# Attention products with the exponentials as the stationary operand, and token-major attention gates, in a hybrid encoder layer

## What was changed

The exponentials become the stationary operand of the value products, 128 keys by 128 queries for one head. The moving operand is the value tile of a key head with a column of ones beside it, 65 columns, so output and sum come out with tokens on the partitions. VectorE adds the sink, takes the reciprocal, and multiplies each head's 64 columns by reciprocal and gate. The gates `ag` are therefore computed token-major, as 34 tiles of up to 128 tokens by 512 channels in place of 40 of 128 channels by 416 tokens. The gated output is transposed back by TensorE, four transposes per item, and copied by ScalarE. The sample streams form two items of 32 queries in place of four of 16. The early merge gates are one Tanh each, computed up to four blocks ahead. All four pool groups stand among the gates.

```diff
-NG_GATES = 3
+GATES_BESIDE = {3: 3, 2: 2, 1: 1, 0: 0.8}
+AHEAD = 4
...
+    gates = [(h, t) for h in range(2) for t in range(NT + 1)]
     n_taken = 0
-    for kind, a in pool_parts(0, NG_GATES * NCH):
-        if pool_step(kind, a, lambda: bk.rot(0, 8)):
+
+    def agates(upto):
+        nonlocal n_taken
+        while n_taken < min(upto, len(gates)):
+            h, t = gates[n_taken]
+            step("ag", h, t, banks=[bk.rot(0, 8)], blocks=[("ag", 4 * h + k, 0) for k in range(4)])
             n_taken += 1
-            while gates and (40 - len(gates)) * n_pool < n_taken * 40:
-                gate(*gates.pop(0))
-    for g in gates:
-        gate(*g)
-
-
-    items = [(t, 0, kb) for t in range(NT) for kb in range(2)]
-    for n in range(4):
-        items.insert(2 * EARLY_TILES + 2 + 5 * n, (NT, n // 2, n % 2))
-    n_first = 2 * EARLY_TILES
+
+    due = 0.0
+    for kind, a in pool_parts():
+        pool_step(kind, a)
+        if kind == "pu":
+            due += GATES_BESIDE[a[1]] / 2
+            agates(int(due))
+    agates(len(gates))
+    step("early")
+
+
+    items = [(t, kb) for t in range(NT) for kb in range(2)]
+    for n in range(2):
+        items.insert(2 * EARLY_TILES + 4 + 9 * n, (NT, n))
+    n_first = 2 * EARLY_TILES + 1
...
+    def gates_of(jb):
+        return [("gm1", (jb, c, w)) for c in range(EARLY) for w in range(2)]
+
+    def branches_of(jb):
+        return [("br1", (jb, c, w)) for c in range(EARLY) for w in range(2)]
+
+    first = []
+    ahead = [p for jb in range(AHEAD) for p in gates_of(jb)]
+    late = list(LATE_VALUES)
+    for n, p in enumerate(ahead):
+        first.append(p)
+        if late and (n + 1) * len(LATE_VALUES) >= (len(LATE_VALUES) - len(late) + 1) * len(ahead):
+            first.append(("v", (late.pop(0),)))
+    later = []
+    for jb in range(8):
+        later += branches_of(jb)
+        if jb + AHEAD < 8:
+            later += gates_of(jb + AHEAD)
+    later += [("fin", a) for a in fins[:FINS_EARLY]]
...
+    def turned(item):
+        step("tr", *item, banks=[dense_bank()])
...
+        if n:
+            turned(items[n - 1])
         od = [bk.use(2), bk.use(3)]
         step("pv", *item, banks=od)
         step("norm", *item, banks=od)
...
+        aT = qm
+        mT = ga[:, :, :].rearrange("p t c -> p (t c)")[:, 0:NCH * 8 * CH].rearrange("p (c b n) -> p c b n", c=NCH, b=8)
...
+        vv = carve(2244).bitcast(BF16).rearrange("p (t g c) -> p t g c", t=NT + 1, g=4)
...
-                elif kind == "norm":
-                    t, sq, kb = a
-                    q0, nq = item_shape(t, sq)
-                    b, u = banks[1]
-                    n_n += 1
+                    e.activation(out=praw[0:nk, n % 2, :, 0:W], in_=pb01[0:nk, :, 0:W], func=AF.Exp, scale=0.125).then_inc(sc_gone, 1)
+                elif kind == "tr":
+                    t, kb = a
+                    b, u = banks[0]
                     e.wait_ge(filled[b], u)
-                    if n_n > 2:
-                        e.wait_ge(ain, n_n - 2)
-                    ds = dsb[:, n_n % 2, 0:4 * nq]
-                    e.activation(out=ds, in_=pb[b][:, 0:4 * nq], func=AF.Ln).then_inc(emptied[b], 1)
-                    e.wait_ge(emptied[b], u)
-                    e.activation(out=ds, in_=ds, func=AF.Exp, scale=-1.0).then_inc(rd_done, 1)
+                    e.activation(out=aT[:, kb * 4:(kb + 1) * 4, tile_cols(t)], in_=pb[b][:, :].bitcast(BF16)[:, 0:512].rearrange("p (r q) -> p r q", r=4)[:, :, 0:rows(t)], func=AF.Copy).then_inc(emptied[b], 1)
...
-                elif kind == "th":
-                    jb, = a
-                    e.wait_ge(*gone(("gm1", jb, EARLY - 1, 1)))
-                    e.activation(out=z1, in_=z1, func=AF.Ln, bias=1.0).then_inc(ln_done, 1)
-                    if jb >= 2:
-                        e.wait_ge(*gone(("br1", jb - 2, EARLY - 1, 1)))
-                    e.wait_ge(ln_done, jb + 1)
-                    e.activation(out=th1[:, jb % 2, :, :], in_=z1, func=AF.Exp, scale=-1.0).then_inc(th_done, 1)
...
-                    e.activation(out=z1[:, 2 * c + w, :], in_=pb[b][:, 0:CH], func=AF.Exp, scale=-1.0).then_inc(emptied[b], 1)
+                    e.activation(out=th1[:, jb % AHEAD, 2 * c + w, :], in_=pb[b][:, 0:CH], func=AF.Tanh, scale=0.5).then_inc(emptied[b], 1)
...
                 elif kind == "norm":
-                    t, sq, kb = a
-                    q0, nq = item_shape(t, sq)
-                    b, u = banks[0]
+                    t, kb = a
+                    m = rows(t)
                     n_n += 1
-                    ds = dsb[:, n_n % 2, 0:4 * nq]
+                    i = n_n % 2
+                    if n_n == 1:
+                        e.wait_ge(esink_done, 1)
+                        e.wait_ge(*gone(("ag", 1, NT)))
+                    for b, u in banks:
+                        e.wait_ge(filled[b], u)
+                    e.tensor_tensor(out=den[0:m, i, 0, :].rearrange("p (f r) -> p f r", f=2), in0=pb23[0:m, :, :, 64],
+                                    in1=es_t[0:m, kb * 8:(kb + 1) * 8].rearrange("p (f r) -> p f r", f=2), op=ALU.add).then_inc(den_done, 1)
+                    e.wait_ge(den_done, n_n)
+                    e.reciprocal(out=den[0:m, i, 1, :], in_=den[0:m, i, 0, :]).then_inc(rd_done, 1)
                     e.wait_ge(rd_done, n_n)
-                    e.tensor_tensor(out=ds, in0=pb[b][:, 0:4 * nq], in1=ds, op=ALU.mult).then_inc(emptied[b], 1)
-                    e.wait_ge(emptied[b], u)
-                    if n_n == 1:
-                        e.wait_ge(*gone(("gate", "ag", 7, NCH - 1)))
-                    gs = ga[:, kb * 4:(kb + 1) * 4, q0:q0 + nq]
-                    e.tensor_tensor(out=gs, in0=ds.rearrange("p (r q) -> p r q", r=4), in1=gs, op=ALU.mult).then_inc(ain, 1)
+                    for hf in range(2):
+                        b, u = banks[hf]
+                        for r in range(4):
+                            gs = ga[0:m, t, kb * 512 + r * 128 + hf * 64:kb * 512 + r * 128 + hf * 64 + 64]
+                            ins = e.scalar_tensor_tensor(out=gs, in0=pb23[0:m, hf, r, 0:64], scalar=den[0:m, i, 1, hf * 4 + r:hf * 4 + r + 1], in1=gs, op0=ALU.mult, op1=ALU.mult)
+                        ins.then_inc(emptied[b], 1)
...
-                    e.tensor_tensor(out=tt[:, n_m % 2, w, :], in0=pb[b][:, 0:CH], in1=th1[:, jb % 2, 2 * c + w, :], op=ALU.mult).then_inc(emptied[b], 1)
+                    e.scalar_tensor_tensor(out=tt[:, n_m % 2, w, :], in0=th1[:, jb % AHEAD, 2 * c + w, :], scalar=1.0, in1=pb[b][:, 0:CH], op0=ALU.add, op1=ALU.mult).then_inc(emptied[b], 1)
...
+                elif kind == "ag":
+                    h, t = a
+                    b, u = banks[0]
+                    weights(blocks)
+                    if u > 1:
+                        e.wait_ge(emptied[b], u - 1)
+                    for kc in range(8):
+                        wg = ring[:, number[blocks[kc // 2]] % RING, (kc % 2) * 512:(kc % 2 + 1) * 512]
+                        ins = e.matmul(pb[b][0:rows(t), :], lhsT=hT[:, kc, tile_cols(t)], rhs=wg, start=(kc == 0), stop=(kc == 7))
                     ins.then_inc(filled[b], 1)
...
                     for hf in range(2):
-                        e.matmul(pb[bd][hf * 64:(hf + 1) * 64, 0:W].rearrange("p (r q) -> p r q", r=4), lhsT=ones_bf[:, :],
-                                 rhs=esr[:, kb, hf, :].unsqueeze(2).to_broadcast([128, 4, nq]), start=True, stop=False)
-                    kts = [kt for kt in range(2) if a + (kt,) in n_score]
-                    for kt in kts:
-                        n = n_score[a + (kt,)]
-                        e.wait_ge(pt_full, n)
-                        first, last = kt == kts[0], kt == kts[-1]
-                        nk = key_tile(t, sq, kb, kt, 0)[2]
-                        for hf in range(2):
-                            kk, v_, nk = key_tile(t, sq, kb, kt, hf)
-                            ins = e.matmul(pb[bo][hf * 64:(hf + 1) * 64, 0:W], lhsT=v_, rhs=pt[0:nk, n % 4, hf, 0:W], start=first, stop=last)
-                        if last:
-                            ins.then_inc(filled[bo], 1)
-                        for hf in range(2):
-                            ins = e.matmul(pb[bd][hf * 64:(hf + 1) * 64, 0:W], lhsT=ones_bf[0:nk, :], rhs=pt[0:nk, n % 4, hf, 0:W], start=False, stop=last)
-                        if last:
-                            ins.then_inc(filled[bd], 1)
+                        for r in range(4):
+                            for kt, n, i in parts:
+                                nk = score_shape(t, kt)[0]
+                                c0 = (i * 4 + r) * m
+                                ins = e.matmul(pb23[0:m, hf, r, 0:65], lhsT=pt[0:nk, n % 4, hf, c0:c0 + m], rhs=value_tiles(t, 2 * kb + hf, kt)[i],
+                                               start=((kt, n, i) == parts[0]), stop=((kt, n, i) == parts[-1]))
+                        ins.then_inc(filled[banks[hf][0]], 1)
+                elif kind == "tr":
```

(121 more changed lines are left out.)

236 lines of the change are left out of this document (111 added, 125 removed).

## The computation

```python
h = rmsnorm(x, norm_gain); z = h @ w_in            # 1024 -> [q|k|v|ag|pu|pg|ma|mp], 6656 columns
q, k = rmsnorm(q, q_gain), rmsnorm(k, k_gain)      # 16 query heads, 4 key heads, 64 wide
# attention, window of 128 in chunks of 64
logits = q.k * 64**-0.5 + bias
m = max(logits, s); p = exp(logits - m)
denom = sum(p) + exp(s - m)                        # s: a sink per head
attn_o = (p / denom) @ v
# pooling: trailing means over 2, 4, 8, 16 tokens on 4 channel groups
pool_o = ((mean_w(pu) - pu) @ pool_w[g]) * pool_scale
a = (attn_o * silu(ag)) @ w_attn_br
p = (pool_o * silu(pg)) @ w_pool_br
y = x + (sigmoid(ma) * a + sigmoid(mp) * p) @ w_out
```

## Where the time went without the edit

| | before |
|---|---|
| time, median of 3 runs (lowest to highest) | 704.33 us (703.27 to 705.47) |
| span of the profiled execution, slowest core | 701.9 us |
| spans of all 8 cores | 696.9 to 701.9 us |
| TensorE matmul busy (share of the span) | 655.3 us (93%) |
| VectorE busy | 295.5 us (42%) |
| ScalarE busy | 336.5 us (48%) |
| GpSimd busy | 172.4 us (25%) |
| mean granted TensorE clock, by core | 0.993 to 1.000 |

### Profiler output for the unedited kernel

How to read it: one execution, slowest core, us unless ns; L and a number is a source line. 1 busy time by engine, 2 the same in 40 slices (tenths; PEclk the granted TensorE clock), 3 DMA queues, 4 the chain that set the end, 5 groups by cost and what they waited for, 6 DMA issues and landing times.

```text
span 701.9 us, 12264 instructions; the slowest of 8 cores (696.9 to 701.9 us)
## 1 busy us (share of the span) xinstructions
PE 655.3 (93%) x3868; PEld 344.5 (49%) x3868; DVE 295.5 (42%) x466; ACT 336.5 (48%) x596; POOL 172.4 (25%) x235
## 2 busy tenths in 40 slices
PE   3898899899999899988879999999999999999998
PEld 1554454355555455543334444444455555555554
DVE  3476643400013354448985545455632222222243
ACT  4577879833333233358777877766511111111100
POOL 4000020000037865320011222222313232333300
PEclk9999999899999999999999999999999999999999
DMA  8999894222311323130026344534489867554463
GB/s 196 235 249 102 144 183 61 31 29 33 45 17 16 46 31 46 21 55 1 1 31 132 50 72 61 78 53 68 60 163 200 192 140 147 111 118 67 69 178 147
DMA packets 36559, 64.62 MB, mean 92 GB/s; under 512 B 3697, under 2 KB 18225, under 8 KB 36498
## 3 DMA queue, kind: packets, MB, share of 16 engines
q0 software_dynamic: 17840, 31.79, 31.4%
q1 hardware_dynamic: 18656, 32.05, 17.1%
q10 hardware_dynamic: 2, 0.00, 0.0%
HBM read 83.44 MB, written 12.64 MB: 137 GB/s over the span
## 4 chain that ended last, share of the span: by engine, by line
PE 71%; ACT 9%; issue 7%; DMA 5%; POOL 5%; DVE 3%; ACTq 0%; SPq 0%; DVEq 0%; POOLq 0%
PE psum L998 60%; DMA ring<-wts 4%; PE psum L1075 2%; ACT arena L762 2%; PE psum L1105 2%; PE psum L1109 2%; ACT ga L706 2%; ACT ga L731 1%; POOL arena L666 1%; PE psum L1095 1%; DMA gp<-x 1%; PE psum L1052 1%; POOL arena L670 1%; PE psum L1127 1%; POOL arena L674 1%
## 5 line engine op out<-in xcount | busy, mean ns | idle before, releaser
L998 PE MATMUL psum<-hT,ring 128*128 128x416 bf16 x2000 | 376.3, 342 | 4.2 <-DVE hT L843 2.1
L998 PEld LDWEIGHTS psum<-hT,ring 128*128 128x128 bf16 x2000 | 193.0, 98 | 166.4 <-issue 21.6
L617 POOL DMA_DIRECT2D ring<-wts x118 | 64.4, 548 | 284.1 <-PE psum L998 260.5
L821 ACT ACTIVATE arena<-psum 128x416 bf16<-128x416 f32 x48 | 24.8, 518 | 122.3 <-PE psum L998 122.3
L966 DVE SCALAR_TENSOR_TENSOR arena<-arena,psum 128x416 f32<-128x416 bf16 x48 | 28.2, 588 | 109.4 <-PE psum L998 109.4
L762 ACT ACTIVATE arena<-psum 128x1024 bf16<-128x1024 f32 (+1 forms) x70 | 65.4, 934 | 15.7 <-PE psum L1075 15.2
L896 DVE TENSOR_TENSOR arena<-arena 128x1024 bf16<-128x1024 bf16 (+1 forms) x70 | 45.3, 649 | 49.2 <-ACT arena L762 37.6
L998 PE MATMUL psum<-ga,ring 128*128 128x416 bf16 x320 | 62.9, 339 | 1.2 <-DMA ring<-wts 1.2
L998 PE MATMUL psum<-gp,ring 128*128 128x416 bf16 x320 | 62.9, 339 | 0.0
L998 PE MATMUL psum<-qm,ring 128*128 128x416 bf16 x320 | 58.4, 339 | 0.0
L924 DVE TENSOR_TENSOR arena<-arena 128x860 f32<-128x860 f32 (+1 forms) x20 | 21.4, 1071 | 76.4 <-ACT arena L786 70.0
(11 more groups left out here) (84 smaller groups left out, 625.0 us busy)
## 6 DMA issues: line engine op xcount, KB each, us to landing
ring<-wts POOLq DMA_DIRECT2D x118, 256.0 KB, 4.5
gp<-x SPq DMA_DIRECT2D x16, 512.0 KB, 18.6
yT<-arena SPq DMA_DIRECT2D x28, 208.0 KB, 2.2
arena<-xT SPq DMA_DIRECT2D x6, 832.0 KB, 6.3
scr<-ga SPq DMA_DIRECT2D x1, 3072.0 KB, 33.5
arena<-scr SPq DMA_DIRECT2D x4, 512.0 KB, 6.4
pw_sb<-xT SPq DMA_DIRECT2D x6, 208.0 KB, 4.4
xrx<-xT SPq DMA_DIRECT2D x6, 208.0 KB, 5.4
```

The lines of the kernel that those rows point to most:

```text
L617: e.dma_start(out=ring[:, i % RING, :], in_=wts[STORED.index((typ, j))]).then_inc(w_in[i % RING], 16)
L821: e.activation(out=th[:, n_m % 2, w, :], in_=pb[b][:, 0:CH], func=AF.Tanh, scale=0.5).then_inc(emptied[b], 1)
L998: ins = e.matmul(pb[b][:, 0:CH], lhsT=wb[:, kc, :], rhs=src[:, kc, cols(c)], start=(kc == 0), stop=(kc == 7))
```

## On the chip

Change in run time: +3.4%.

The kernel after takes 728.25 us (median of 4 runs, 726.04 to 730.31) against 704.56 us before (703.27 to 705.47). The ratio is 1.0345, with a 95% interval of 1.0317 to 1.0372: slower by about 24 us. The profiled execution has a span of 727.7 us on its slowest core, against 701.9 us. The times given are medians of all runs of a kernel; the ratios leave out the few runs in which one die had a lower granted clock, and without these no median moves by more than 1 us.

A forecast was written before the change was run, and what follows sets the result against it. TensorE was taken to bound the attention stretch, stopping mostly for ScalarE. Savings of 9, 9, 4 and 1 us against costs of 11, 2.6 and 1 gave about -8 to -9 us: 695 us, range 681 to 709.

The forecast's parts named there:

- token-major gates would cost 2.6 us: Gates ag: streaming 34 x 8 x 512 columns instead of 40 x 8 x 416 takes 58.9 against 56.3 us.
- The value products: Attention items: sixteen 65-column products at 55 ns, 0.88 us against 1.20, so 30 full items give back about 9 us.
- ScalarE: Attention stretch: ScalarE loses passes and gains 34 copies, so 9 of the score products' 13.3 us wait come back.
- the rival: Attention items: load and product in series, then VectorE's ten small operations hold things back; 715 us, slower given 0.18.
- the four transposes of each item: Attention output: four added TensorE transposes per item with a small gap, 34 x 0.32 = 11 us more.
- The end of pooling: Where pooling ends: a TensorE bubble costing perhaps 1 us.
- Fewer changes of tile shape: Beside the value products: fewer shape changes and two sample items fewer give back another 4 us.
- The prediction's way to slower: Attention items: serial weight loads and VectorE's small operations make the time 715 us; chance of slower 0.18.
- Its first half: Value products: 65 columns cannot hide the weight load, so both run in series at about 0.1 us, 1.6 us an item.
- Its second half: Attention items: VectorE's ten small operations per item, 0.21 us each, hold back the banks and the transposes.

The follow-up runs named there:

- the second edit: Seven late value tiles follow the first seven early merge gates one to one, against the run with the second half's gate weights in their own space; 704.21 us.

## Looking back

### Why the prediction was wrong

The prediction was 695 us with a range of 681 to 709, 75% for faster; the kernel took 728.25 us, slower by 3.4%.

**The step that failed: token-major gates would cost 2.6 us.** For the gates `ag`, 34 tiles in place of 40, the sum priced only the columns that TensorE streams (58.9 against 56.3 us), and it took the order of the loads for unchanged. The real cost was in the ring, the eight slots through which all weight blocks pass. A token-major gate tile reads four blocks at once and all four come back at the same moment, after 17 tiles, so the next blocks are asked for too late: TensorE stood for 7.8 us where the second half of the gates begins and for 7.1 us where the merge gates begin. Seven value tiles (products that compute v), spread over the first attention items, held two more slots and cost a third wait of 4.5 us. This is the main cause of the outcome. With the second half's weights in a space of their own the kernel took 714.37 us, and with the value tiles moved forward as well 704.21 us, ratio 1.0001 to the kernel before: 24.0 us, as much as the loss. On the slowest core, where the spans differ by 26.7 us, 18.5 us of this are the waits themselves, about 6 us the half clock right behind them, and about 3 us a half clock behind smaller stops that the second edit also took away (the last two are estimates from the timelines).

**The clock was left out.** The prediction counted every product at full pace. The kernel after had mean granted clocks of 0.974 to 0.981, against 0.993 to 1.000, because each long stop was followed by a stretch at 1.2 GHz: eight gate products took 3.26 us in place of 1.89 after the first wait, and after the third wait, of 4.5 us, two groups of eight took 2.93 and 2.19 us in place of 1.57 each. So a stop cost more than its length. The clock fell behind smaller stops as well: behind waits of 1.3 us for ScalarE and 0.9 us for VectorE, eight products took 2.75 us in place of 1.57. With the value tiles moved and the weight waits gone the clock was 0.993 to 0.995.

**The value products: right in direction, too small.** The prediction took 55 ns for each product of 65 columns, the pace of a transpose, and 9 us in all. The trace has 31 ns, so an item's products fell from 1.20 to 0.49 us, 30 x 0.71 = 21 us. That this lies on the path was shown by issuing forty products per item instead of sixteen, so that they last 1.20 us again: 27.6 us came on top, against a kernel with all three weight waits taken away. The term was mis-sized by 12 us, in the kernel's favour, so it hid a part of what the sum had left out.

**ScalarE: the mechanism held.** The prediction took back 9 of the 13.3 us that score products wait for ScalarE; the trace shows 6.6 back. ScalarE is busy for 289.0 us in place of 336.5. Exp and Tanh alternate in the new attention stretch, with one table load ahead of them and none between, 1.28 us:

```profile
L782 ACT ACT_TABLE_LOAD x1 | 1.3, 1283 | 0.0
```

This agrees with the Trainium skill, "ScalarE: Activation LUTs", section "Table sets: the hidden batching unit", which has exp and tanh in one set.

**VectorE: named as part of the rival, missing from the sum.** The prediction gave the four transposes of each item 11 us in all, with a small gap each. Their own work is 34 items at about 0.3 us, but they also waited 10.1 us for the scaled output, since adding the sink, the reciprocal and eight products of 64 columns take VectorE 2.2 us per item, against two operations of 0.69 us before. With two wide operations in place of the eight the kernel of 704.21 us was 10.4 us faster, 693.77 us.

**The end of pooling: 1 us predicted, 4.1 us measured.** TensorE stood for 3.7 us before the last pool product. Two gate tiles held back to fill that wait brought 704.21 down to 700.12 us.

**Fewer changes of tile shape: 4 us predicted, with the two sample items fewer.** Between 300 and 560 us the stationary operand changes its shape 171 times in the trace before and 163 times in the trace after. At about 0.1 us a change that is under 1 us. The changes that the old value products made are gone, but the new sample items make 30 and more of their own. No run took this term by itself.

**The sample items: missing.** Two items of 32 queries cost 2.36 us each in value products, 98 ns a product, since they alternate between 128 and 32 keys and each change costs some 0.09 us; before, one of the four small items had 0.4 us of them. That is 2 x 2.4 - 4 x 0.4 = 3 us more.

The prediction's way to slower, at 715 us, was half right. Its first half failed: weight load and product did not run in series at 0.1 us, as the 31 ns show. Its second half held: VectorE's ten small operations do delay the transposes, by the 10 us above. The ring stood in neither. With the ring put right, the gain of 21 us from the products and 6.6 us from ScalarE, 27.6 us, was still spent: transposes about 10 us, VectorE 10 us, the end of pooling 4 us, sample items 3 us, gate columns 2.6 us. These add up to 29.6 us, 2 us more than the gain, where 704.21 against 704.06 us says that they are equal. The gate columns and the transposes are priced from their pace and not by a run of their own.

### What to carry to other kernels

When a change turns the loop around so that one step reads several blocks of a ring, list when each slot comes back and when the block that takes it is first read; a busy-time sum shows nothing of this, and here it was most of 24 us. Where slots come back together, load the next group elsewhere or let the blocks finish at different times. And price a wait of several microseconds on TensorE at more than its length, since the products behind it ran at half clock. A change of tile shape has its price as well: where short products alternate between two shapes, grouping those of one shape is worth a try, which no run here made.

### What the runs showed of the hardware

A product with a stationary operand of 128 keys by 128 columns and 65 moving columns takes 29 to 31 ns from start to start, its weight load included. With 128 keys by 32 columns it takes 39 ns. Where one product has 128 keys and the next has 32, or the other way round, the start comes 126 to 129 ns after the last one. The same step stands elsewhere: a product of 416 columns is followed after 176 ns by one of its own shape and after 271 ns by a score product, whose stationary operand has 64 rows.

The Trainium skill, "TensorE: Matmul & The Clock Gate", section "LDWEIGHTS (loading the stationary operand)", makes the load time grow with the columns (P / 1.2 ns, which is 107 ns for 128 and 27 ns for 32). Here load and product together took 31 ns with 128 columns, and the measurement decides. The section "Weight-path perf modes — Fast Weight Load (FWL) and DoubleRow" of the same page says that the fast weight load is on when the number of weights is 128; that 128 columns came faster than 32, 31 against 39 ns, is in line with it.

The granted clock also fell without a stop: in the run with the value products issued two and a half times, TensorE had work all through the sixty short products of a sample item, with a change of tile shape at two of three, and the projection behind them ran at 2.95 us for eight products on core 3, the pace of 1.2 GHz (1.57 us at 2.4 GHz). The view by windows of core 4 of that run has the clock (the third number from the right) fall while these products run, from 488.5 to 494.9 us:

```profile
489.00:492.00 3.00, 3.00 (x33) 2.04 (x31) 0.69 (x1) 0.93 (x2) 0.00 (x0) 1.00 0.54 86
492.00:495.00 3.00, 3.00 (x26) 1.83 (x26) 0.00 (x0) 0.00 (x0) 0.00 (x0) 0.61 0.00 0
495.00:500.00 5.00, 5.00 (x17) 1.86 (x18) 2.79 (x12) 1.02 (x1) 1.06 (x1) 0.55 0.00 0
```

Four weight blocks asked for together landed late: in the kernel after the four loads issued from 243.40 us took 5.2 to 8.8 us to land, against a median of 4.6 us over all loads.
